# First feed-forward projection of a two-block model by seven half products per unit in place of eight

## The chip, the cores and the metric

The kernel runs on one core of one Trainium2 chip. The metric is the device time of one execution in microseconds (us): the median of three timed runs. One further execution was recorded by the hardware profiler; all rows below are from it.

## What is computed

Two model blocks and a final norm over 512 tokens of width 1024, in float32. The change touches the feed-forward part of the first block alone:

```
h2 = rmsnorm(x, norm_ffn)                       # 512 x 1024
gate, up = split(h2 @ w_ffn_in, 2)              # w_ffn_in 1024 x 5632, so 2816 columns each
x = x + (silu(gate) * up) @ w_ffn_out           # w_ffn_out 2816 x 1024
```

Beside it runs a small product `silu(c) @ w_ada` (1024 x 3072) whose 24 column tiles ("ada tiles") are worked off one per unit; its result is used only later, in the second block.

## The kernel before, in words

Everything is kept transposed: 128 features on the partitions, the 512 tokens along the free dimension. Each float32 factor is split into a high part that TensorE takes in its fast float32 form (`hhi`, `whi`, `ahi`) and a remainder (`hlo`, `wlo`, `alo`); each product of two 128-blocks is then three matmuls, high·high, high·low and low·high.

The first feed-forward projection is worked in 22 units (the constant `FT`). A unit is 128 gate columns and the 128 up columns that belong to them, a weight block of 1024 x 256. Four engines and the SyncE queue (SP) work on it:

- SP loads the raw weights of a unit in two transfers of 512 KB (lines 577, 578) into one of two slots of `raw`, when the slot's remainder has been made, and one ada tile of 512 KB (line 616).
- ScalarE (ACT) makes `whi` for the whole unit by one copy of 128x2048 (line 470), when TensorE has finished the unit that used the slot before.
- VectorE (DVE) makes `wlo` by one subtraction of 128x2048 (line 1291) in these units. GpSimd (POOL), which does the same subtraction elsewhere (line 474), does only the first of them and then waits for the next projection.
- TensorE (PE) computes the gate tile and the up tile (lines 496 to 498): 8 blocks of the contraction x 3 matmuls of 512 columns, each tile in one of the four PSUM banks `acc`. Then one small matmul for the ada tile (line 2325).
- DVE multiplies the gate tile by the token norm (line 1600), ACT takes the sigmoid (line 941), DVE multiplies by gate and by up (lines 1602, 1606), ACT rounds to `ahi` (line 944), DVE subtracts to `alo` (line 1609). DVE also multiplies an ada tile by `silu(c)` (line 1583, 128x1024) and folds it by three additions of 512, 256 and 128 elements (lines 1586 to 1590).

Each engine has its own list of instructions, worked strictly in the order written; the order between engines is set by semaphores. Loops over the units are written with the unit before or after interleaved. The stage in front is the output projection of the first mixer (`U_OUT`, eight tiles k = 0 to 7), in which DVE adds the tile to `xres` (line 1572), ACT squares it (line 697) and makes `hhi` (line 931), and DVE adds up the squares (line 1316) and makes `hlo` (line 1575). POOL makes the `wlo` of these units. The stage behind is the second feed-forward projection (`U_FOUT`), 11 blocks of the contraction per tile.

## Time and profile before

| | |
|---|---|
| median of 3 runs | 1326.63 us (1326.61 to 1326.68) |
| the profiled execution, its time | 1326.1 us |
| its span in the trace | 1324.3 us |
| granted TensorE clock, mean | 0.999 of full speed |

The profiled execution's own time is 1.8 us more than its span (what lies ahead of the first and behind the last instruction) and 0.5 us under the median of the runs. A row of the trace gives the start in us, the duration in us, the engine, the line, the operation, and written tile <- read tiles with partitions x elements. A matmul's duration is its latency; matmuls overlap, so their pace is read from the distance of their starts.

### The profile page before, as it was taken

Reading aid. Unit: us, or ns where it says so; the run is one execution under the profiler, and the core shown is the slowest. Engines: PE = TensorE matmul, PEld = TensorE weight load, DVE = VectorE, ACT = ScalarE, POOL = GpSimd, SP = SyncE. Lnnn points to the kernel's source line nnn. Section 1 sums busy time; section 2 is a strip of 40 time slices with the busy share of each in tenths; the row PEclk is TensorE's granted clock in tenths of the full one; section 3 lists DMA queues with packets and bytes.
Section 4 is the critical chain, followed back from the end, with each engine's and each line's share of the span. In section 5 each row is a group of like instructions: output and inputs, shape, how many; then the busy total and the mean of one; then the engine's idle time right before and its main releaser. Section 6 shows DMA issues by size and latency. Waiting matters only on the chain.

```text
span 1324.3 us, 21028 instructions
## 1 busy us (share of the span) xinstructions
PE 1313.0 (99%) x8137; PEld 1090.3 (82%) x8137; DVE 720.1 (54%) x1293; ACT 574.8 (43%) x797; POOL 338.3 (26%) x95
## 2 busy tenths in 40 slices
PE   8999999999999999999999999999999999999997
PEld 6888989888888888888888888777788888888886
DVE  4643241664556766666744480222397778845336
ACT  5745263462344222222223252555665565654333
POOL 6421222225333000000134304422211112124441
PEclk9999999999999999999999999999999999999999
DMA  6332323224235455555432343333223222323321
GB/s 189 96 96 64 95 64 91 74 75 159 96 96 137 142 138 144 138 141 139 123 109 88 109 106 109 93 100 90 63 65 88 73 65 67 95 66 102 119 96 64
DMA packets 199637, 134.55 MB, mean 102 GB/s; under 512 B 5719, under 2 KB 190920, under 8 KB 199574
## 3 DMA queue, kind: packets, MB, share of 16 engines
q1 hardware_dynamic: 198342, 131.41, 34.1%
q10 hardware_dynamic: 848, 1.60, 0.3%
q8 instruction: 47, 0.77, 0.3%
q0 software_dynamic: 384, 0.64, 0.2%
q14 instruction: 16, 0.13, 0.0%
HBM read 131.51 MB, written 2.12 MB: 101 GB/s over the span
## 4 chain that ended last, share of the span: by engine, by line
PE 98%; DVE 1%; ACT 0%; DMA 0%; issue 0%; ACTq 0%; DVEq 0%
PE acc L496 22%; PE acc L498 22%; PE acc L497 22%; PE acc L505 3%; PE acc L507 3%; PE acc L506 3%; PE acc L520 1%; PE acc L519 1%; PE acc L521 1%; PE acc L2648 1%; PE acc L2647 1%; PE acc L2646 1%; PE acc L2501 1%; PE acc L2503 1%; PE acc L2502 1%; PE mid L2546 1%
## 5 line engine op out<-in xcount | busy, mean ns | idle before, releaser
L474 POOL TENSOR_TENSOR wlo<-raw,whi 128x2048 fp32r<-128x2048 f32 (+1 forms) x74 | 323.2, 4369 | 947.1 <-ACT whi L470 947.1
L496 PE MATMUL acc<-hhi,whi 128*128 128x512 f32 x896 | 353.4, 394 | 0.0
L497 PE MATMUL acc<-hlo,whi 128*128 128x512 f32 x896 | 349.0, 389 | 0.0
L498 PE MATMUL acc<-hhi,wlo 128*128 128x512 f32 x896 | 348.9, 389 | 0.0
L470 ACT ACTIVATE whi<-raw 128x2048 fp32r<-128x2048 f32 (+1 forms) x108 | 200.0, 1851 | 106.8 <-PE acc L498 90.3
L498 PEld LDWEIGHTS acc<-hhi,wlo 128*128 128x128 f32 x896 | 168.2, 188 | 35.5
L496 PEld LDWEIGHTS acc<-hhi,whi 128*128 128x128 f32 x896 | 168.3, 188 | 34.5 <-issue 0.9
L497 PEld LDWEIGHTS acc<-hlo,whi 128*128 128x128 f32 x896 | 168.4, 188 | 33.7 <-issue 0.2
L1291 DVE TENSOR_TENSOR wlo<-raw,whi 128x2048 fp32r<-128x2048 f32 (+1 forms) x34 | 76.5, 2249 | 22.8 <-ACT whi L470 22.8
L505 PE MATMUL acc<-hhi,whi 128*128 128x512 f32 x160 | 65.4, 409 | 0.0
L496 PE MATMUL acc<-ahi,whi 128*128 128x512 f32 x165 | 64.4, 390 | 0.0
L941 ACT ACTIVATE fsg<-fsg 128x512 f32<-128x512 f32 x22 | 13.9, 632 | 116.0 <-DVE fsg L1600 116.0
L498 PE MATMUL acc<-ahi,wlo 128*128 128x512 f32 x165 | 64.2, 389 | 0.0
L497 PE MATMUL acc<-alo,whi 128*128 128x512 f32 x165 | 64.2, 389 | 0.0
L507 PE MATMUL acc<-hhi,wlo 128*128 128x512 f32 x160 | 62.6, 391 | 0.0
L506 PE MATMUL acc<-hlo,whi 128*128 128x512 f32 x160 | 62.4, 390 | 0.0
L505 PEld LDWEIGHTS acc<-hhi,whi 128*128 128x128 f32 x160 | 30.0, 188 | 9.1 <-issue 3.5
L519 PE MATMUL acc<-whi,hhi 128*128 128x256 f32 x128 | 37.0, 289 | 0.0
L497 PEld LDWEIGHTS acc<-alo,whi 128*128 128x128 f32 x165 | 31.0, 188 | 6.4
L498 PEld LDWEIGHTS acc<-ahi,wlo 128*128 128x128 f32 x165 | 31.0, 188 | 6.4
L496 PEld LDWEIGHTS acc<-ahi,whi 128*128 128x128 f32 x165 | 31.0, 188 | 6.4
L521 PE MATMUL acc<-whi,hlo 128*128 128x256 f32 x128 | 36.2, 283 | 0.0
(421 smaller groups left out, 2303.4 us busy)
## 6 DMA issues: line engine op xcount, KB each, us to landing
raw<-in_w_in_dram SPq DMA_DIRECT2D x56, 512.0 KB
raw<-in_w_in_dram SPq DMA_DIRECT2D x26, 1024.0 KB
raw<-in_w_ffn_in_dram SPq DMA_DIRECT2D x44, 512.0 KB
ada<-in_w_ada_dram SPq DMA_DIRECT2D x24, 512.0 KB, 3.8
raw<-in_w_ffn_out_dram SPq DMA_DIRECT2D x16, 704.0 KB
raw<-in_w_out_dram SPq DMA_DIRECT2D x8, 1024.0 KB
xnat<-in_x_dram SPq DMA_DIRECT2D x8, 512.0 KB, 6.0
raw<-in_w_branch_gla_dram SPq DMA_DIRECT2D x4, 1024.0 KB
```

The lines of the kernel that those rows point to most:

```text
L470: nc.scalar.activation(whi[:, slot, 0:n], raw[:, slot, 0:n], ACT.Copy).then_inc(s_unit_hi, 1)
L474: nc.gpsimd.tensor_tensor(wlo[:, slot, 0:n], raw[:, slot, 0:n], whi[:, slot, 0:n].bitcast(f32), ALU.subtract).then_inc(s_unit_lo, 1)
L496: nc.tensor.matmul(acc[bank][:, :], h, xh[:, k, :], start=(k == 0), stop=False)
L497: nc.tensor.matmul(acc[bank][:, :], h, xl[:, k, :], start=False, stop=False)
L498: last = nc.tensor.matmul(acc[bank][:, :], lo, xh[:, k, :], start=False, stop=(k == nk - 1))
L505: nc.tensor.matmul(acc[bank][:, :], whi[:, slot, ws], hhi[:, k, :], start=(k == 0), stop=False)
L506: nc.tensor.matmul(acc[bank][:, :], whi[:, slot, ws], hlo[:, k, :], start=False, stop=False)
L507: last = nc.tensor.matmul(acc[bank][:, :], wlo[:, slot, ws], hhi[:, k, :], start=False, stop=(k == KT - 1))
L519: nc.tensor.matmul(o, xh[:, k, xs], h, start=(k == 0), stop=False)
L521: last = nc.tensor.matmul(o, xl[:, k, xs], h, start=False, stop=(k == KT - 1))
L941: A(fsg[:, j, :], fsg[:, j, :], ACT.Sigmoid).then_inc(s_f_sig, 1)
L1291: V.tensor_tensor(wlo[:, slot, 0:n], raw[:, slot, 0:n], whi[:, slot, 0:n].bitcast(f32), ALU.subtract)\
```

## The change

A unit's weights A (contraction 1024 x 256 columns) and the tokens B (1024 x 512) are each cut in four: A by halves of the contraction (512 each) and by gate or up, B by halves of the contraction and by halves of the tokens (256 each). The four quarters of the result then come from seven products of half size (Winograd's form of Strassen's method) and additions, in place of eight:

- P1 and P2 are products of plain quarters, P5, P6, P7 and P3 use the weight sums S1 to S4, P5, P6, P7 and P4 the token differences T1 to T4.
- The token differences are made once, in the output projection's stage; S1 to S4 (four additions of 128x512) are made by DVE for each unit.
- ACT makes seven blocks of `whi` of 128x512 per unit (`block_hi`), POOL seven blocks of `wlo` of 128x512 (`block_lo`), all of them on POOL now. Each block has one buffer: it is made anew once PE has used it for the unit before.
- PE makes per product 4 blocks of the contraction x 3 matmuls of 256 columns.
- DVE puts the quarters together by five additions of 256 columns out of PSUM (`comb_*`); ACT copies two products out of PSUM (`p6_out`, `gate_out`).
- The multiplication of the ada tile moves from DVE (one of 1024) to ACT (eight of 128, `ada_mul`).
- The activations are no longer split as they come: they are kept in float32 (`fa`), and `ahi` and `alo` are made at the end of the stage (`a_hi` on ACT, `a_low` on DVE).
- The load of a unit waits until POOL has made the last remainder of the unit two before.

The core of the diff. On VectorE, the sums, the additions out of PSUM (`comb_v` and `comb_w` stand for the five), and the order of a unit:

```diff
+            def weight_sums(v, slot):
...
+                dve.wait_ge(s_unit_in[slot], fin_loaded(v, slot))
...
+                V.tensor_tensor(s1, a21, a22, ALU.add).then_inc(s_w_sum, 1)
+                V.tensor_tensor(s3, a11, a21, ALU.subtract).then_inc(s_w_sum, 1)
+                dve.wait_ge(s_w_sum, v * 4 + (W_SUM0 + S1 + 1))
+                V.tensor_tensor(s2, s1, a11, ALU.subtract).then_inc(s_w_sum, 1)
+            def last_sum(v, slot):
+                if not (isinstance(v, int) and v < 2):
+                    dve.wait_ge(s_w_lo, v * 7 + W_LO0)
+                dve.wait_ge(s_w_sum, v * 4 + (W_SUM0 + S2 + 1))
+                V.tensor_tensor(by_k(s_block(v, S4)), w_part(slot, 0, 1), by_k(s_block(v, S2)), ALU.subtract)\
+                    .then_inc(s_w_sum, 1)
...
+            def comb_v(v):
+                dve.wait_ge(*handed_on(v, R6))
+                V.tensor_tensor(fv[:, :], fc6[:, :], acc[R1][:, 0:H], ALU.add).then_inc(s_comb, 1)
+            def comb_w(v):
+                dve.wait_ge(s_prod, prod_done(v, P7))
+                dve.wait_ge(s_comb, v * 4 + (COMB0 + 1))
+                V.tensor_tensor(fw[:, :], fv[:, :], acc[R7][:, 0:H], ALU.add).then_inc(s_comb, 1)
...
+                V.tensor_tensor(fn[:, :], fgate[:, :], nrs[:, :], ALU.mult).then_inc(s_f_norm, 1)
...
+                V.tensor_tensor(fup[:, :], fgate[:, :], fup[:, :], ALU.mult).then_inc(s_comb, 1)
...
+                V.tensor_tensor(cols(fa, v), fup[:, :], fn[:, :], ALU.mult).then_inc(s_f_a, 1)
...
+            def gate_up(v, j, sums=True):
+                comb_12(v - 1)
+                gate_norm(v - 1)
+                if sums:
+                    weight_sums(v + 1, 1 - j)
+                gate_times_up(v - 1)
+                activated(v - 1)
+                comb_v(v)
+                if sums:
+                    last_sum(v + 1, 1 - j)
+                comb_w(v)
+                comb_22(v)
+                ada_sum(v, j)
+                comb_21(v)
```

The three lines between are `gate_norm`, `gate_times_up` and `activated`; `activated` waits for ACT's sigmoid. `comb_12` waits for P3 of its unit, `comb_22` for P5, `comb_21` for P4; each reads one SBUF tile and one PSUM bank. On ScalarE, GpSimd, TensorE and SyncE:

```diff
+            def gate_up(v, j):
+                block_hi(v, j, P3)
+                gate_sigmoid(v - 1)
+                block_hi(v + 1, 1 - j, P1)
+                p6_out(v)
+                block_hi(v + 1, 1 - j, P6)
+                ada_mul(v, j, 0, 2)
+                block_hi(v + 1, 1 - j, P7)
+                ada_mul(v, j, 2, 5)
+                block_hi(v + 1, 1 - j, P5)
+                ada_mul(v, j, 5, 8)
+                gate_out(v)
+                block_hi(v + 1, 1 - j, P2)
+                block_hi(v + 1, 1 - j, P4)
...
+            def block_lo(v, slot, m):
+                pool.wait_ge(s_w_hi, v * 7 + (W_HI0 + m + 1))
+                nc.gpsimd.tensor_tensor(by_k(w_block(wlo, m)), w_source(v, slot, m),
+                                        by_k(w_block(whi, m)).bitcast(f32), ALU.subtract).then_inc(s_w_lo, 1)
...
+                pe.wait_ge(s_w_lo, v * 7 + (W_LO0 + m + 1))
...
+                    mm(o, w_hi[:, ws], xh, start=(m in (P1, P6, P7, P5) and k == 0), stop=False, skip_group_check=True)
+                    mm(o, w_hi[:, ws], xl, start=False, stop=False, skip_group_check=True)
+                    last = mm(o, w_lo[:, ws], xh, start=False, stop=(k == KT // 2 - 1), skip_group_check=True)
...
+                    if m in (P1, P6, P7, P5):
+                        pe.wait_ge(*handed_on(v - 1, R_OF[m]))
+                    else:
+                        pe.wait_ge(s_comb, v * 4 + (COMB0 + {P2: 1, P4: 2, P3: 3}[m]))
...
+            def gate_up_load(i, j):
+                sp.wait_ge(s_w_lo, i * 14 + ((j - 1) * 7 + W_LO0))
```

So P2 waits for `comb_v`, P4 for `comb_w`, P3 for `comb_22` of its own unit, and P1, P6, P7, P5 for the bank to be handed on by the unit before (P5 by `comb_12`, P7 by `comb_21`). POOL and PE take the products in the order P1, P6, P7, P5, P2, P4, P3; PE takes the first unit as P1, P5, P6, P7, P2, P4, P3. In the stage in front, on VectorE, behind the addition of a tile k of 4 and more (a tile below 4 has one difference of 256 and two remainders of 256):

```diff
+                    V.tensor_tensor(t3, h2[:, LATE], h1[:, LATE], ALU.subtract).then_inc(s_t, 1)
+                    dve.wait_ge(s_t, done + 1)
+                    V.tensor_tensor(t2, t3, h1[:, EARLY], ALU.add).then_inc(s_t, 1)
+                    dve.wait_ge(s_t, done + 2)
+                    V.tensor_tensor(t4, h2[:, EARLY], t2, ALU.subtract).then_inc(s_t, 1)
+                    dve.wait_ge(s_norm_hi, nth(1) + k + 1)
+                    V.tensor_tensor(hlo[:, k, :], h2, hhi[:, k, :].bitcast(f32), ALU.subtract).then_inc(s_norm_lo, 1)
+                    dve.wait_ge(s_t_hi, T_HI0 + k + 1)
+                    V.tensor_tensor(t_lo[:, :, n, :], t_full[:, :, n, :], t_hi[:, :, n, :].bitcast(f32),
+                                    ALU.subtract).then_inc(s_t_lo, 1)
                 norm_add(0, k)
...
+                if k == 5:
+                    dve.wait_ge(s_x_tr, 2 * KT)
+                    weight_sums(0, 0)
+                    last_sum(0, 0)
```

## Rows read from the trace of the kernel before

**Rows 1.** The page: busy time of the engines, and the chain that ended last.

```profile
PE 1313.0 (99%) x8137; PEld 1090.3 (82%) x8137; DVE 720.1 (54%) x1293; ACT 574.8 (43%) x797; POOL 338.3 (26%) x95
...
PE 98%; DVE 1%; ACT 0%; DMA 0%; issue 0%; ACTq 0%; DVEq 0%
```

**Rows 2.** Windows, 20 units of the projection (columns in the first line).

```profile
core 0: us, PE busy (x) PEld busy (x) DVE busy (x) ACT busy (x) POOL busy (x), PEclk, DMA share, GB/s
426.00:645.00 219.00, 219.00 (x984) 181.69 (x984) 148.95 (x181) 62.16 (x60) 0.00 (x0) 1.00 0.51 142
```

**Rows 3.** Timeline of PE: first and last of ten matmuls of 512 columns in a row.

```profile
429.75 0.39 PE L498 MATMUL acc<-hhi,wlo 128*128 128x512 f32 x1
...
431.79 0.39 PE L498 MATMUL acc<-hhi,wlo 128*128 128x512 f32 x1
```

**Rows 4.** Timeline of SP: the ada loads of units three apart, issued after PE's ada matmul.

```profile
437.23 0.37 SPq L616 DMA_DIRECT2D ada<-in_w_ada_dram  x1
...
470.62 0.37 SPq L616 DMA_DIRECT2D ada<-in_w_ada_dram  x1
```

**Rows 5.** Timeline of PE: first and last of fourteen matmuls of 256 columns in a row.

```profile
99.33 0.28 PE L520 MATMUL acc<-wlo,hhi 128*128 128x256 f32 x1
...
100.89 0.28 PE L521 MATMUL acc<-whi,hlo 128*128 128x256 f32 x1
```

**Rows 6.** Timeline of ACT: one instruction each of 512, 256 and 128 elements.

```profile
367.33 0.63 ACT L697 ACTIVATE nsq<-xres 128x512 f32<-128x512 f32 x1 [6.09 <-DVE xres L1572]
...
768.65 0.42 ACT L718 ACTIVATE nsq<-nsq 128x256 f32<-128x256 f32 x1
...
848.10 0.39 ACT L1040 ACTIVATE apr<-apr,amax 128x128 f32<-128x128 f32 x1
```

**Rows 7.** Timeline of POOL: undisturbed subtractions of 1024, 2048 and 1408 elements.

```profile
20.25 2.35 POOL L1991 TENSOR_TENSOR wup<-wup,wup 32x1024 fp32r<-32x1024 f32 x1
...
348.60 4.61 POOL L474 TENSOR_TENSOR wlo<-raw,whi 128x2048 fp32r<-128x2048 f32 x1 [6.26 <-ACT whi L470]
...
673.13 3.22 POOL L474 TENSOR_TENSOR wlo<-raw,whi 128x1408 fp32r<-128x1408 f32 x1 [4.74 <-ACT whi L470]
```

**Rows 8.** The tile `ada`: DVE's three foldings (ns, min/median/max), and the page's row of its loads.

```profile
L1586 DVE TENSOR_TENSOR ada<-ada x24: 691/692/3593, 412.2 to 658.3; 128x512 f32<-128x512 f32 x24
L1588 DVE TENSOR_TENSOR ada<-ada x24: 424/425/427, 412.9 to 661.9; 128x256 f32<-128x256 f32 x24
L1590 DVE TENSOR_TENSOR ada<-ada x24: 291/292/294, 413.4 to 662.4; 128x128 f32<-128x128 f32 x24
...
ada<-in_w_ada_dram SPq DMA_DIRECT2D x24, 512.0 KB, 3.8
```

**Rows 9.** Timeline of DVE while POOL works from 348.60 to 353.21.

```profile
350.07 0.69 DVE L1560 TENSOR_TENSOR sig_ga<-sig_ga,acc 128x512 f32<-128x512 f32 x1 [2.63 <-PE acc L498]
350.80 2.97 DVE L1563 TENSOR_TENSOR sig_ga<-sig_ga,gbm 128x512 f32<-128x512 f32 x1
```

**Rows 10.** Timelines of DVE and POOL where DVE was working first.

```profile
294.19 4.89 DVE L1549 TENSOR_TENSOR olo<-o_all,ohi 128x512 fp32r<-128x512 f32 x8
...
297.30 4.03 POOL L2006 TENSOR_TENSOR pwlo<-pwraw,pwhi 128x1024 fp32r<-128x1024 f32 x1 [5.39 <-ACT pwhi L896]
...
657.02 1.22 DVE L1583 TENSOR_TENSOR ada<-ada,small 128x1024 f32<-128x1024 f32 x1
...
657.63 3.69 POOL L474 TENSOR_TENSOR wlo<-raw,whi 128x1408 fp32r<-128x1408 f32 x1 [235.41 <-ACT whi L470]
```

**Rows 11.** Windows (columns as in rows 2): PE stands still for a microsecond.

```profile
12.00:15.00 3.00, 1.97 (x18) 1.76 (x17) 1.59 (x3) 2.38 (x5) 3.00 (x7) 1.00 0.86 148
```

**Rows 12.** Timelines of DVE and POOL in the stage in front: additions of tiles 4 and 7.

```profile
384.62 4.62 POOL L474 TENSOR_TENSOR wlo<-raw,whi 128x2048 fp32r<-128x2048 f32 x1 [5.93 <-ACT whi L470]
...
385.43 0.69 DVE L1572 TENSOR_TENSOR xres<-xres,acc 128x512 f32<-128x512 f32 x1 [2.87 <-PE acc L498]
...
402.64 0.69 DVE L1572 TENSOR_TENSOR xres<-xres,acc 128x512 f32<-128x512 f32 x1 [1.12 <-PE acc L498]
```

More of the change, by code:

```diff
@@ new lines, in _ @@
+            comb_v(0)
+            weight_sums(1, 1)
+            comb_w(0)
+            last_sum(1, 1)
+            comb_22(0)
+            comb_21(0)
+            ada_sum(0, 0)
+            gate_up(1, 1)
+            with dve.Fori(1, FT // 2 - 1) as i:
+                gate_up(i * 2, 0)
+                gate_up(i * 2 + 1, 1)
+            gate_up(FT - 2, 0)
+            v = FT - 1
+            comb_12(v - 1)
+            gate_norm(v - 1)
+            a_low(0)
+            a_low(1)
+            gate_times_up(v - 1)
@@ new lines, in _ @@
+            activated(v - 1)
+            comb_v(v)
+            a_low(2)
+            comb_w(v)
+            a_low(3)
+            a_low(4)
+            comb_22(v)
+            dve.wait_ge(s_unit_hi, U_FOUT + 1)
+            V.tensor_tensor(wlo[:, 0, 0:FT // 2 * P], raw[:, 0, 0:FT // 2 * P], whi[:, 0, 0:FT // 2 * P].bitcast(f32),
+                            ALU.subtract).then_inc(s_unit_lo, FT + 1)
+            a_low(5)
+            comb_21(v)
+            ada_sum(v, 1)
+            a_low(6)
@@ L1618, in _ @@
+            comb_12(v)
+            gate_norm(v)
+            a_low(7)
+            gate_times_up(v)
+            a_low(8)
+            a_low(9)
+            activated(v)
+            for k in range(10, FT):
+                a_low(k)
             V.tensor_tensor(nrs[:, :], nrs[:, :], nrs[:, :], ALU.mult).then_inc(s_f_norm, 1)
@@ L2351, in ffn_out @@
-                tile(U_FOUT, j, j % 2, 0, 4, i, nk=half, ncol=P, xh=ahi[:, ks, :], xl=alo[:, ks, :])
+                b, _, free = TL(U_FOUT, j, 4, i)
+                pe.wait_ge(s_acc_free[b], free)
+                for k in range(half):
+                    n, ws = j % 2 * half + k, slice(k * P, (k + 1) * P)
+                    if first and j < 2:
+                        pe.wait_ge(s_f_lo, n + 1)
+                    mm(acc[b][:, :], whi[:, j % 2, ws], ahi[n][:, :], start=(k == 0), stop=False)
+                    mm(acc[b][:, :], whi[:, j % 2, ws], alo[:, n, :], start=False, stop=False)
+                    last = mm(acc[b][:, :], wlo[:, j % 2, ws], ahi[n][:, :], start=False, stop=(k == half - 1))
@@ L2353, in _ @@
+                last.then_inc(s_acc_full, 2 * FT + 1 if first and j == 0 else 1)
+                if first and j == 0:
+                    ada_tile(FT - 1, 1)
             for j in range(4):
```

339 lines of the change are left out of this document (252 added, 87 removed).

## The prediction

> **What bounds the kernel now.** I read the page's busy times and its chain first: TensorE is busy for 99% of the span and 98% of the chain that ended last is PE, while POOL is busy for 26% [rows 1]. So a change is worth what it does to PE's list, until another engine keeps PE waiting. The windows of the projection itself come next: over 219 us PE is never idle, the granted clock is 1.00, DVE is busy for 149 us, ACT for 62, and POOL does nothing at all [rows 2]. Two timelines give the pace. Ten matmuls of 512 columns start within 2.04 us, so one takes 2.04 / 9 = 0.227 us [rows 3]; and the ada loads that follow PE's ada matmul stand 33.39 us apart for three units, 11.13 us per unit [rows 4]. That is 48 x 0.227 = 10.88 us and 0.25 us for the ada matmul: PE's list and nothing else.
>
> **What PE gains.** Fourteen matmuls of 256 columns start within 1.56 us: 0.120 us each [rows 5], where half of 0.227 would be 0.113. A product is 12 of them, 1.44 us; seven are 10.08 us, with the ada matmul 10.33 us. So PE's own list gets shorter by 0.80 us per unit, 17.6 us over 22 units: 7.3% of the unit, not the eighth that seven for eight suggests. This is got only if the other engines deliver a unit's seven blocks in 10.33 us.
>
> **What the others get, each by itself.** ACT: seven blocks and the sigmoid of 512 (0.63 each), two copies of 256 (0.42), eight of 128 (0.39 at most) [rows 6]: 8 x 0.63 + 2 x 0.42 + 8 x 0.39 = 9.0 us, which fits under 10.33 us. POOL: undisturbed, 2048 elements take 4.61 us and 1408 take 3.22 [rows 7], 2.17 ns per element and 0.16 us fixed; this gives 2.38 for 1024 where the row shows 2.35. So 512 take 1.27 us and seven 8.9 us, which fits too. DVE: seven instructions of 512 at 0.69, the three foldings at 0.69, 0.42 and 0.29 [rows 8], five additions of 256 out of PSUM, taken at the 256 folding's 0.42: 8.3 us, which fits. The removed 2048 subtraction and the ada multiplication cost nothing before, since PE covered them.
>
> **What DVE and POOL get together.** This decides. While POOL subtracts from 348.60 to 353.21 [rows 7], a DVE addition with one operand in PSUM takes its usual 0.69 us, but the next one, with both operands in SBUF, takes 2.97 us and ends at 353.77, 0.56 us behind POOL's end [rows 9]: it waited for the whole of POOL's instruction. It holds the other way round: POOL's 1408 elements take 3.69 us in place of 3.22 when they meet a DVE instruction of that kind; they end 3.08 us behind its end, 0.14 us less than alone [rows 10]. So the two kinds exclude each other. The kernel before has POOL idle in this stage and never pays; the new one puts POOL in it for most of the time. Per unit, the excluded work is, on POOL, seven blocks, each 1.27 - 0.14 = 1.13 us behind a DVE instruction; on DVE, all with two SBUF operands, four weight sums, `gate_norm`, `gate_times_up`, `activated` and the first folding at 0.56 us, and the smaller foldings at 0.42 - 0.13 = 0.29 and 0.29 - 0.13 = 0.16. That is 7.91 + 4.48 + 0.45 = 12.84 us; where two of POOL's blocks follow each other the second costs 1.27, so I take **13.0 us per unit**. Only the five `comb_*` go on beside POOL. Bounds: with all of POOL's fixed 0.16 us hidden and DVE's foldings beside the gaps, about 12.0; with no overlap at all 8.9 + 5.5 + 0.7 = 15.1. I stay near the lower end because rows 9 and 10 are this very pair of instructions.
>
> Walked through in order, a unit agrees. When P3 of unit v-1 ends, DVE does `comb_12`, `gate_norm`, three sums, `gate_times_up`, `activated` and `comb_v`, and P2 of unit v waits for the last; meanwhile PE has P1, P6, P7, P5 and the ada matmul, 6.01 us. DVE alone would need 5.0. But DVE comes late, since the foldings of the unit before alternate with POOL's P6, P7 and P5; `gate_norm` then waits for a POOL block, and one more slips in ahead of `activated`, which must wait for `gate_times_up`. `comb_v` comes 7.1 us after P3, and PE waits 1.1 us. Next `last_sum` waits for POOL's P3 block, loses the turn to the P1 block behind it, and holds up `comb_w`, and P4 waits 1.5 us. 10.33 + 1.1 + 1.5 = 12.9. PE stands still twice per unit; a stop of 1.0 us left the granted clock at 1.00 [rows 11], so I add nothing for the clock.
>
> The load of a unit is released by POOL's last block of the unit two before, in this walk 7.8 us ahead of the sums that need it. One load of 512 KB lands 3.8 us after its issue [rows 8]; two, sharing the queue, lie between 5 and 8 us. I take it as covered; without that cover each missing microsecond is a microsecond per unit.
>
> **Start.** From tile 4 on, each tile's DVE work is one chain: addition 0.69, ACT's scaled copy 0.63, three differences that wait for each other 3 x 0.42, ACT's high parts of 768 elements some 0.9 (between its 512 and 1408), their remainder 0.95, the norm's addition 0.69, with the hand-overs 5.5 us. Four tiles take 22 us, the sums for unit 0 2.4, the wait for POOL's 384.62 block 2.4, and four of POOL's first blocks between them 4.5: from 385.43 on [rows 12] the last difference is ready near 416. PE ends the stage in front at 402.6 [rows 12], has P1 and P5 to do, and then stands before the last block of P6. After it come 0.4 us of P6, four products (5.8) and the norm's matmuls (0.9): unit 0 ends near 423 in place of 402.6 + 10.9 + 0.9 = 414.4. I put down **+8 us** (3 to 12).
>
> **End.** `a_hi` and `a_low` take 0.63 and 0.61 us per block, and PE uses one per 3 x 0.227 = 0.68 us; ten of 22 lie in the last unit. I put down **+1 us** (0 to 4).
>
> **The sum.** 21 units x (13.0 - 11.13) = 39.3; with 8 and 1 it is +48 us. On the profiled execution's 1326.1 us, 0.5 us under the median, that gives **1374 us**.
>
> **Rivals.** (1) *The lock doesn't bind*: pieces of 512 slip past each other, and PE's list counts. Then 1326.1 - 17.6, with 3 us at the start and 1 at the end: 1312 us. For it: every engine fits into 10.33 us by itself. Against it: each meeting in the trace cost the later one the rest of the earlier one [rows 9, 10]. It decides where the sum of both falls under 10.33 us, and it stands at 12.84. 7%. (2) *They take turns strictly*. In rows 10 DVE's eight instructions follow each other every 0.61 us, and POOL, begun at 297.30, took 4.03 us in place of 2.38: it let two DVE instructions pass that began after it, at 297.85 and 298.46. I therefore let DVE's runs go ahead of POOL. If every DVE instruction is followed by a POOL block instead, the six on the way to `comb_v` cost 6 x 0.56 + 5 x 1.13 + 2 x 0.42 = 9.9 us against PE's 6.0, a unit is 14.2 us, and the time 1326.1 + 21 x 3.07 + 9 = 1400 us. 20%. (3) *More overlap than counted*, the lower bound of 12.0 us with a start of 5: 1326.1 + 18 + 6 = 1350 us. 10%. (4) *The loads come late* by 1 us: 1374 + 21 = 1395 us. 5%.
>
> The Trainium skill, "SBUF — State Buffer", section "SBUF: two separate sides", speaks against this change: a VectorE instruction with two SBUF inputs and a GpSimd instruction that reads SBUF exclude each other for the whole of an instruction, and the one that starts first has it. The trace agrees on the exclusion; on the order it differs, since at 297.30 the one that waited was passed twice, and strict order of arrival would bring the time of rival (2).
>
> **How the numbers follow.** The forecast has 58%, from 1362 to 1386 (period and start within their likely bounds). The range of 1345 to 1403 takes in rivals (3) and (4) and the nearer half of (2), and leaves out (1). A measurement of this kernel can tell about 0.2%, 2.7 us, from no change. Faster is rival (1), 7%; within 0.2% needs a unit of about 10.7 us, 2%; slower 91%.
>
> **What would show it.** Right: POOL's blocks of 512 and DVE's two-operand instructions never overlap but for some 0.15 us at the seam, the sum of both fills the unit of 13 us, PE is idle ahead of P2 and P4 with DVE named as releaser, PE's matmuls still start every 0.12 us at clock 1.00, and unit 0 stands before P6. Wrong: units of under 11 us; DVE two-operand instructions of 0.69 us in the midst of a POOL block; PE waiting mostly for POOL's `wlo` or for loads; a granted clock under 1.00 in the stage.

## Result and profile after

The changed kernel takes 1404.74 us (median of four runs, 1403.32 to 1406.25) where the kernel before takes 1326.62 us: a ratio of 1.0591, interval 1.0578 to 1.0603. It is slower, as forecast, but the forecast of 1374 us was 30.7 us too low, and the time lies 1.7 us above the range. The profiled execution took 1403.32 us, with a span of 1401.5 us and a mean granted clock of 0.978.

The page first: busy times, the granted clock in 40 slices, and the chain that ended last (answers to rows 1).

```profile
PE 1326.2 (95%) x8929; PEld 1135.9 (81%) x8929; DVE 846.8 (60%) x1471; ACT 698.8 (50%) x1181; POOL 559.8 (40%) x247
...
PEclk9999999999988999999999999999999999999999
...
PE 76%; DVE 11%; issue 9%; ACT 2%; DVEq 1%; POOL 0%; DMA 0%; SPq 0%; ACTq 0%; POOLq 0%
```

PE is busy for 95% of a longer span, POOL's 338.3 us have become 559.8, and only 76% of the chain is PE's: 11% is now DVE's. The slices with a clock of 8 are the start of the stage, from 385 us on. The windows of the stage itself (columns as in rows 2):

```profile
440.00:700.00 260.00, 217.88 (x1653) 212.12 (x1651) 235.69 (x288) 147.01 (x348) 202.77 (x134) 0.94 0.42 115
```

Over 260 us PE stands still for 42 us, DVE is at work or held for 236 of them and POOL for 203, and the granted clock is 0.94. In rows 2 PE never stood, POOL did nothing and the clock was 1.00.

**One unit.** Timeline of DVE from gate_norm (L1832) over the three sums (L1748 to L1751), gate_times_up (L1837) and activated (L1842) to comb_v (L1808):

```profile
541.65 1.05 DVE L1832 TENSOR_TENSOR fn<-fgate,nrs 128x512 f32<-128x512 f32 x1
542.62 0.68 DVE L1748 TENSOR_TENSOR fs<-raw 128x512 f32<-128x512 f32 x1
543.22 0.68 DVE L1749 TENSOR_TENSOR fs<-raw 128x512 f32<-128x512 f32 x1
543.82 0.68 DVE L1751 TENSOR_TENSOR fs<-fs,raw 128x512 f32<-128x512 f32 x1
544.43 1.79 DVE L1837 TENSOR_TENSOR fup<-fgate,fup 128x512 f32<-128x512 f32 x1
546.36 1.52 DVE L1842 TENSOR_TENSOR fa<-fup,fn 128x512 f32 x1
547.81 0.41 DVE L1808 TENSOR_TENSOR fv<-fc,acc 128x256 f32<-128x256 f32 x1
```

Timeline of POOL, its blocks of the same stretch (the last row holds three):

```profile
540.85 1.30 POOL L2304 TENSOR_TENSOR wlo<-fs,whi 128x512 fp32r<-128x512 f32 x1
543.96 1.70 POOL L2304 TENSOR_TENSOR wlo<-raw,whi 128x512 fp32r<-128x512 f32 x1 [1.81 <-ACT whi L947]
545.63 5.08 POOL L2304 TENSOR_TENSOR wlo<-fs,whi 128x512 fp32r<-128x512 f32 x3
```

Timeline of PE, the first matmul of P2:

```profile
548.35 0.49 PE L2651 MATMUL acc<-hhi,whi 128*128 128x256 f32 x1 [2.27 <-DVE fv L1808]
```

Three kinds of rows stand here. The sums take 0.68 us each while POOL waits for its next block. gate_times_up takes 1.79 us: POOL's block that began at 543.96 got its turn behind the third sum and ended at 545.66, and gate_times_up ends 0.56 us after it. activated meets the next block in the same way, 1.52 us. comb_v, with one operand in PSUM, takes its 0.41 us beside any block. PE waits 2.27 us for it. The distance to comb_v of the unit before (534.74) is 13.07 us, where the prediction had 13.0.

**The clock.** Timeline of PE behind the same wait two units earlier:

```profile
521.00 0.46 PE L2651 MATMUL acc<-hhi,whi 128*128 128x256 f32 x1 [2.27 <-DVE fv L1808]
...
521.26 0.42 PE L2652 MATMUL acc<-hlo,whi 128*128 128x256 f32 x1
...
524.46 0.34 PE L2652 MATMUL acc<-t_lo,whi 128*128 128x256 f32 x1
...
524.64 0.28 PE L2653 MATMUL acc<-t_hi,wlo 128*128 128x256 f32 x1
...
524.76 0.28 PE L2651 MATMUL acc<-t_hi,whi 128*128 128x256 f32 x1
```

From 521.00 to 524.46 there are 17 matmuls of 256 columns, 0.216 us apart; from 524.64 on they are 0.120 us apart as in rows 5. So after standing 2.27 us PE came back at the lower of its two levels (1.2 of 2.4 GHz) and gave 17 matmuls at it. The Trainium skill, "TensorE: Matmul & The Clock Gate", section "Part 1: The HAM clock gate (the "warmup" mystery)", says that the gate on the array's clock is set by how busy TensorE has been recently, 1.2 GHz when idle and 2.4 GHz when busy; the trace agrees, with 0.216 us behind the stop and 0.120 us later. Windows of the unit between the two waits and of the next (columns as in rows 2):

```profile
534.00:548.00 14.00, 10.80 (x86) 10.40 (x86) 13.71 (x17) 9.37 (x25) 11.68 (x9) 1.00 0.54 147
548.00:562.00 14.00, 12.04 (x86) 11.84 (x86) 11.73 (x15) 6.62 (x16) 10.13 (x8) 0.88 0.36 102
```

It happens in about every second unit: behind nine of the 19 stops from unit 2 on the matmuls come at the lower level. Of the 19 distances of comb_v between units 2 and 21, ten are 13.05 to 13.18 us and eight are 14.13 to 14.40; the last, into unit 21, which has no sums beside it, is 11.73. Seven of the long distances begin with such a stop. The eighth, 14.39 us, comes one unit after one: behind the stop that ends at 575.67 the distance is still 13.15. The ninth stop, which ends at 685.07, has 13.18 us behind it.

**Where the time went, by stage.** By the prediction's own figures PE alone would have comb_v of unit 2 at 430.0 us (402.4, where the projection began before, 0.9 for the norm, two units of 10.33, and 6.0 us up to P2), needs 19 x 10.33 = 196.3 us to comb_v of unit 21, and 680.3 us from there to the end (676.0 from the first matmul of the second projection at 648.33 before, and 4.3 for P2, P4 and P3). This is 1306.6 us, the span before less 17.6. What each stage takes beyond that, in us. The forecast is put in the same terms: unit 0 to 423, 13.0 us for unit 1 and 7.1 up to comb_v give the start, 19 x 13.0 the units, and the end is what is left of 1374 less 1.8 us.

| | start, to comb_v of unit 2 | 19 units | end | span |
|---|---|---|---|---|
| forecast | 13.1 | 50.7 | 1.8 | 1372.2 |
| changed kernel | 22.9 | 60.3 | 11.8 | 1401.5 |
| e1 clock kept | 26.0 | 52.0 | 12.8 | 1397.4 |
| e2 small blocks | 13.0 | 0.0 | 11.2 | 1330.8 |
| e3b small sums | 19.5 | 20.8 | 11.0 | 1357.9 |
| e4b gate in PSUM | 20.4 | 29.3 | 10.5 | 1366.8 |
| e5 order at the end | 23.4 | 62.9 | 5.8 | 1398.6 |
| e6 start | 25.0 | 61.3 | 11.7 | 1404.6 |
| e7 start again | 20.9 | 60.4 | 12.1 | 1400.0 |
| e8 all parts | 19.0 | 22.5 | 5.1 | 1353.2 |
| e9 comb_v earlier | 19.9 | 15.9 | 5.0 | 1347.3 |
| e10 order again | 12.7 | 14.4 | 7.0 | 1340.7 |
| e11 first sum earlier | 13.0 | 7.5 | 6.7 | 1333.8 |

Three terms of about 10 us each are missing from the forecast: at the start, in the units, at the end. A row is one profiled execution; e2, e3b, e5, e6 and e7 were executed that once, the others four times, and the four times of the changed kernel lie 2.9 us apart. Lists that are the same in both took 22.9 and 23.4 us at the start and 60.3 and 62.9 in the units (changed kernel and e5), so a difference of 2 us in the units says nothing.

**The start.** Timeline of PE, its three longest waits up to unit 1:

```profile
412.85 0.58 PE L2651 MATMUL acc<-hhi,whi 128*128 128x256 f32 x1 [7.30 <-DVE xres L1764]
...
427.32 0.39 PE L2651 MATMUL acc<-hhi,whi 128*128 128x256 f32 x1 [1.18 <-ACT fgate L1046]
...
433.16 0.59 PE L2623 MATMUL mid<-one_col,ada 128*128 128x1 f32 x2 [4.14 <-DVE ada L1804]
```

Timeline of DVE, one difference of the stage in front and the first fold of an ada tile:

```profile
388.52 4.31 DVE L1779 TENSOR_TENSOR t_full<-h_second,h_first 128x256 f32<-128x256 f32 x1 [1.66 <-ACT h_second L1028]
...
430.68 0.69 DVE L1800 TENSOR_TENSOR ada<-ada 128x512 f32<-128x512 f32 x1 [5.51 <-ACT ada L1060]
```

The product that stands 7.30 us is P5: the twelve matmuls of P1 start from 403.89 to 405.27, but the PSUM bank that P5 is to write holds tile 7 of the stage in front until DVE has added it. (The prediction let PE stand later, ahead of the last block of P6.) Unit 0 still ends not far from the forecast (P3 at about 426 us, forecast 423). Unit 1 is what was left out: 1.18 us for gate_out of unit 0, which ACT does behind the norm's table load, then 4.14 us for the first ada tile, whose fold DVE began at 430.68 after 5.51 us of waiting for ACT. From comb_v of unit 0 to that of unit 1 it is 20.58 us. The 388.52 row is the lock in the stage in front: a difference of 256 columns held for 4.31 us by a POOL block of 2048 (387.96 to 392.55). The stops cost the clock here as well. Windows of the start (columns as in rows 2):

```profile
410.00:420.00 10.00, 7.15 (x37) 7.15 (x38) 7.13 (x12) 6.30 (x11) 4.68 (x4) 0.56 0.19 54
...
430.00:440.00 10.00, 6.84 (x35) 6.84 (x36) 9.02 (x12) 5.90 (x13) 4.80 (x5) 0.66 0.53 141
```

Behind the stops of 7.30 and 4.14 us PE's matmuls come 0.213 us apart up to 418.77 and up to 439.2; how much of the 9.8 us this makes was not taken apart.

**The end.** Timeline of PE, its two longest waits:

```profile
721.07 0.50 PE L2684 MATMUL acc<-ahi,whi 128*128 128x512 f32 x1 [1.72 <-DVE alo L1846]
...
738.72 0.80 PE L2684 MATMUL acc<-ahi,whi 128*128 128x512 f32 x1 [4.80 <-POOL wlo L543]
```

Timeline of ACT ahead of the second of them:

```profile
732.76 1.28 ACT L1145 ACT_TABLE_LOAD   x1
734.05 1.38 ACT L539 ACTIVATE whi<-raw 128x1408 fp32r<-128x1408 f32 x1
736.16 1.38 ACT L539 ACTIVATE whi<-raw 128x1408 fp32r<-128x1408 f32 x1 [0.74 <-DMA raw<-in_w_ffn_out_dram]
```

PE waits 4.80 us for the remainder of the second projection's third block. POOL begins it only at 735.50, because ACT makes the high part (L539, 734.05) behind all of a_hi, two ada multiplications and a table load.

### The profile page after: what moved, and what is told of

The parts are those of the page before. It is cut to its first block, busy times and chain, and to the rows that moved or that the text cites. A ratio compares the mean times of both kernels' runs of the same rounds, so it can differ in the third digit from the quotient of the medians.

```text
span 1401.5 us, 24026 instructions
## 1 busy us (share of the span) xinstructions
PE 1326.2 (95%) x8929; PEld 1135.9 (81%) x8929; DVE 846.8 (60%) x1471; ACT 698.8 (50%) x1181; POOL 559.8 (40%) x247
## 4 chain that ended last, share of the span: by engine, by line
PE 76%; DVE 11%; issue 9%; ACT 2%; DVEq 1%; POOL 0%; DMA 0%; SPq 0%; ACTq 0%; POOLq 0%
PE acc L565 12%; PE acc L567 12%; PE acc L566 12%; PE acc L574 3%; PE acc L576 3%; PE acc L575 3%; PE acc L2684 2%; PE acc L2686 2%; PE acc L2685 2%; PE acc L2651 2%; DVE fs L1748 2%; PE acc L2652 2%; PE acc L2653 2%; DVE fup L1837 1%; DVE ada L1802 1%
## 5 line engine op out<-in xcount | busy, mean ns | idle before, releaser
L565 PE MATMUL acc<-hhi,whi 128*128 128x512 f32 x560 | 220.3, 393 | 0.0
L567 PE MATMUL acc<-hhi,wlo 128*128 128x512 f32 x560 | 218.1, 389 | 0.0
L566 PE MATMUL acc<-hlo,whi 128*128 128x512 f32 x560 | 218.0, 389 | 0.0
L539 ACT ACTIVATE whi<-raw 128x2048 fp32r<-128x2048 f32 (+1 forms) x84 | 154.6, 1841 | 97.4 <-PE acc L2686 62.9
L2651 PE MATMUL acc<-hhi,whi 128*128 128x256 f32 x352 | 107.9, 306 | 51.6 <-DVE fv L1808 43.1
L2304 POOL TENSOR_TENSOR wlo<-fs,whi 128x512 fp32r<-128x512 f32 x84 | 132.4, 1595 | 24.6 <-ACT whi L947 23.2
L2304 POOL TENSOR_TENSOR wlo<-raw,whi 128x512 fp32r<-128x512 f32 x66 | 95.2, 1446 | 56.1 <-ACT whi L947 54.2
L2652 PE MATMUL acc<-hlo,whi 128*128 128x256 f32 x352 | 104.9, 298 | 0.0
L2653 PE MATMUL acc<-hhi,wlo 128*128 128x256 f32 x352 | 104.7, 297 | 0.0
L2651 PE MATMUL acc<-t_hi,whi 128*128 128x256 f32 x264 | 80.8, 306 | 0.7 <-DVE fw L1813 0.7
L2652 PE MATMUL acc<-t_lo,whi 128*128 128x256 f32 x264 | 77.5, 294 | 0.0
```

The costliest lines, as they stand in the source:

```text
L539: nc.scalar.activation(whi[:, slot, 0:n], raw[:, slot, 0:n], ACT.Copy).then_inc(s_unit_hi, 1)
L565: nc.tensor.matmul(acc[bank][:, :], h, xh[:, k, :], start=(k == 0), stop=False)
L566: nc.tensor.matmul(acc[bank][:, :], h, xl[:, k, :], start=False, stop=False)
L567: last = nc.tensor.matmul(acc[bank][:, :], lo, xh[:, k, :], start=False, stop=(k == nk - 1))
L2304: nc.gpsimd.tensor_tensor(by_k(w_block(wlo, m)), w_source(v, slot, m), by_k(w_block(whi, m)).bitcast(f32), ALU.subtract).then_inc(s_w_lo, 1)
L2651: mm(o, w_hi[:, ws], xh, start=(m in (P1, P6, P7, P5) and k == 0), stop=False, skip_group_check=True)
```

## Experiments

**e1: the units at full clock.** Twelve small matmuls are added ahead of PE's wait for comb_v.

```diff
+                        if m == P2 and order is not FIRST_ORDER:
+                            keep_clock(M[0], 12)
                         pe.wait_ge(s_comb, v * 4 + (COMB0 + {P2: 1, P4: 2, P3: 3}[m]))
```

> PE gets 12 small matmuls into an unused bank (about 0.17 us each) ahead of its wait for comb_v in every unit but the first; nothing else changes. Theory (the units of 14.2 us are units of 13.06 us in which the granted clock fell after the 2.5 us wait): every unit takes about 13.06 us, some nine units get 1.2 us shorter, 1391 to 1398 us in place of 1404.7, granted clock 1.00 from unit 2 on. Rival (the long units come from another order of DVE's and POOL's turns): the long units stay, and the time is 1402 to 1410 us.

Measured: 1396.92 us (1.0529, interval 1.0512 to 1.0547), as the theory had it; the rival is out. Windows of the stage:

```profile
440.00:700.00 260.00, 259.99 (x2181) 257.95 (x2180) 251.17 (x296) 149.74 (x354) 211.63 (x138) 1.00 0.42 116
```

The clock is 1.00 over the whole stretch, and the distances of comb_v from unit 2 on are 13.06 to 13.42 us up to the last (11.83), with no 14.2 among them. The clock costs 8.3 us in the 19 units (60.3 to 52.0 in the table; the start of the profiled execution took 3.1 us more, and the medians differ by 7.8 us). PE's busy time here counts the fillers.

**e2: POOL's blocks made short.** POOL subtracts 8 of every 128 columns; the other remainders are left as they are.

```diff
-                nc.gpsimd.tensor_tensor(by_k(w_block(wlo, m)), w_source(v, slot, m),
-                                        by_k(w_block(whi, m)).bitcast(f32), ALU.subtract).then_inc(s_w_lo, 1)
+                nc.gpsimd.tensor_tensor(by_k(w_block(wlo, m))[:, :, 0:8], w_source(v, slot, m)[:, :, 0:8],
+                                        by_k(w_block(whi, m)).bitcast(f32)[:, :, 0:8], ALU.subtract).then_inc(s_w_lo, 1)
```

> POOL subtracts only 8 of each 128 columns of a block, so wlo is left mostly undone; every instruction and wait stays. Theory (POOL's and DVE's instructions exclude each other and their sum is the unit): DVE's two-operand instructions fall back to 0.69 us, the unit falls to PE's 10.3 to 10.6 us, and the time to 1325 to 1342 us. Rival (DVE's own list with its hand-overs, ACT or the loads hold the unit): the unit stays above 12 us and the time above 1365 us.

Measured: 1332.61 us. Windows over 200 us:

```profile
440.00:640.00 200.00, 200.00 (x1671) 200.00 (x1671) 150.18 (x291) 150.52 (x353) 55.88 (x133) 1.00 0.56 152
```

PE never stands, and comb_v comes every 10.30 us: PE's own list, forecast at 10.33. Timeline of DVE in e2, gate_times_up and activated:

```profile
503.26 0.73 DVE L1837 TENSOR_TENSOR fup<-fgate,fup 128x512 f32<-128x512 f32 x1
504.15 0.69 DVE L1842 TENSOR_TENSOR fa<-fup,fn 128x512 f32 x1
```

In these units all of DVE's instructions of 512 with both operands in SBUF take 0.68 to 0.74 us again. So all that the units lose is lost to the length of POOL's blocks. The start loses 9.9 us less too, with the same lists. Even so the kernel is 6 us over the one before, because start (13.0) and end (11.2) take more than the 17.6 us that PE saves.

**e3b: the sums made short.** In units 3 to 20 the four weight sums are made for 8 of every 128 columns and left out for the rest.

```diff
+            def sm(v, t):
+                return t if isinstance(v, int) else t[:, :, 0:8]
...
-                V.tensor_tensor(s1, a21, a22, ALU.add).then_inc(s_w_sum, 1)
+                V.tensor_tensor(sm(v, s1), sm(v, a21), sm(v, a22), ALU.add).then_inc(s_w_sum, 1)
```

> The four weight sums of 18 of the 22 units (3 to 20) are made for 8 of every 128 columns alone; POOL's blocks, the order of all lists and the number of instructions stay. Theory (the sum of the excluded work sets the unit): four times some 0.5 us leave the sum of 12.84 us, so a unit takes 10.7 to 11.3 us in place of 13.06, PE's waits ahead of P2 fall under 0.8 us, the granted clock stays at 1.00 there, and the time is 1350 to 1368 us. Rival (turns count, not lengths: a short sum still waits for a whole block of POOL): the unit falls only by what DVE itself is busy, it stays over 12 us and the time over 1375 us.

Measured: 1359.66 us; comb_v every 11.26 us, PE waits 0.71 us for it, both as the theory had them. It is the lengths on both sides that count, and turns alone do not hold the unit over 12 us.

**e4b: three of DVE's instructions get an operand in PSUM.** comb_12, which writes the same bank as ACT's gate_out, waits for it now.

```diff
+        fgate, fsig = M[0], M[1]
...
-                A(fn[:, :], fn[:, :], ACT.Sigmoid).then_inc(s_f_sig, 1)
+                A(fsig[:, :], fn[:, :], ACT.Sigmoid).then_inc(s_f_sig, 1)
...
-                V.tensor_tensor(cols(fa, v), fup[:, :], fn[:, :], ALU.mult).then_inc(s_f_a, 1)
+                V.tensor_tensor(cols(fa, v), fup[:, :], fsig[:, :], ALU.mult).then_inc(s_f_a, 1)
```

> The gate tile and the sigmoid's result are kept in two PSUM banks in place of SBUF, so that gate_norm, gate_times_up and activated have one SBUF and one PSUM operand each; nothing else changes. Theory (only instructions with both operands in SBUF are excluded): three times 0.56 us leave the sum, gate_norm, gate_times_up and activated take about 0.7 us each also in the midst of a POOL block, the unit is 11.2 to 11.8 us in place of 13.06, the granted clock stays higher since PE waits less, and the time is 1355 to 1375 us. Rival (any VectorE instruction that writes or reads one SBUF tensor of 512 elements meets POOL, or the unit is bound by the order of the weight sums): the unit stays over 12.5 us and the time over 1385 us.

Measured: 1368.44 us (1.0319, interval 1.0301 to 1.0336); the time is in the expected range, and a unit takes 11.83 us, just over it. Groups of DVE by line in the changed kernel (activated, gate_times_up, gate_norm: busy time, mean ns of one):

```profile
L1842 DVE TENSOR_TENSOR fa<-fup,fn 128x512 f32 (+1 forms) x19 | 29.6, 1555 | 2.8 <-DVE fup L1837 0.2
...
L1837 DVE TENSOR_TENSOR fup<-fgate,fup 128x512 f32<-128x512 f32 x18 | 21.1, 1170 | 0.0
...
L1832 DVE TENSOR_TENSOR fn<-fgate,nrs 128x512 f32<-128x512 f32 x18 | 15.7, 873 | 0.7
```

and the same three in e4b (gate_norm, activated, gate_times_up):

```profile
L1834 DVE TENSOR_TENSOR fn<-mid,nrs 128x512 f32<-128x512 f32 x17 | 11.7, 691 | 0.7
...
L1844 DVE TENSOR_TENSOR fa<-fup,mid 128x512 f32 x16 | 11.0, 689 | 2.4
...
L1839 DVE TENSOR_TENSOR fup<-mid,fup 128x512 f32<-128x512 f32 x16 | 10.9, 683 | 0.0
```

Means of 1555, 1170 and 873 ns became 683 to 691: these instructions no longer meet POOL. The Trainium skill, "SBUF — State Buffer", section "SBUF: two separate sides", names two SBUF inputs of a VectorE instruction as one of the things that make it exclude a GpSimd instruction that reads SBUF; here the trace agrees, on the very same operations. The sum of the excluded work falls to 12.84 - 3 x 0.56 = 11.16 us, and the unit stands 0.67 us above it.

**e5: the order at the end.**

```diff
             ada_load(FT, 0)
-            ada_load(FT + 1, 1)
             ffn_out_load(0, 2)
+            ada_load(FT + 1, 1)
...
+            ffn_out_split(0, 1)
+            ada_mul(FT, 0, 0, 8)
+            ada_mul(FT + 1, 1, 0, 8)
             nc.scalar.preload_act_table_set(LN_EXP)
```

> Only the order at the end of the stage: SP issues the load of the third block of the second projection ahead of the last ada load, ACT makes that block's high part ahead of the two last ada multiplications and the table load, and these follow it. Theory (the end costs some 9 us more than forecast because this block's remainder comes late): units and start stay, PE's wait of 4.80 us for POOL's wlo falls under 1 us, the clock in the ten microseconds behind it is higher, and the time is 1397 to 1401 us. Rival (POOL's block is late anyway, since it meets DVE's a_low under the same exclusion): the wait stays over 3 us and the time over 1402 us.

Measured: 1400.45 us; the end falls from 11.8 to 5.8 us. PE still waits, but 1.58 us in place of 4.80, and the clock is 1.00 from 720 to 750 us where it was 0.81 to 0.85. Timeline of PE in e5:

```profile
737.49 0.50 PE L2685 MATMUL acc<-ahi,whi 128*128 128x512 f32 x1 [1.58 <-POOL wlo L543]
```

Timeline of POOL, the block it waits for:

```profile
731.80 5.63 POOL L543 TENSOR_TENSOR wlo<-raw,whi 128x1408 fp32r<-128x1408 f32 x1 [8.81 <-ACT whi L539]
```

Timeline of DVE, its run of a_low:

```profile
726.47 7.30 DVE L1847 TENSOR_TENSOR alo<-fa,ahi 128x512 fp32r<-128x512 f32 x12
```

POOL's block begins at 731.80 and takes 5.63 us in place of 3.22: it ends 3.1 us behind the end (734.38) of the one instruction that follows DVE's run of twelve a_low. The run, one instruction every 0.6 us, was not broken for it. So the rival of this experiment holds for the rest of the wait, which was to fall under 1 us by the theory; the time is the theory's. Of the 6.0 us, 3.2 are this wait; that the rest is the clock is likely but was not shown apart.

**e6 and e7: the start.** In e6 DVE adds tile 7 ahead of the rest of tile 6's chain, comb_w of unit 0 comes ahead of the sums, gate_out of unit 0 ahead of the table load, and PE takes the first ada tile behind P5 of unit 1.

```diff
                     V.tensor_tensor(t4, h2[:, EARLY], t2, ALU.subtract).then_inc(s_t, 1)
+                    if k == KT - 2:
+                        tile_out(KT - 1)
...
+            gate_out(0)
             norm_rs(0)
-            gate_out(0)
```

> Only the order at the start of the stage: DVE adds tile 7 of the stage in front before the rest of tile 6's chain, makes comb_w of unit 0 ahead of the sums for unit 1, ACT copies unit 0's gate quarter out ahead of the norm's table load, and PE takes the first ada tile behind P5 of unit 1 in place of P1. Theory (the start is late because P1 lacks its bank until tile 7 is added, and unit 1 stands for the ada tile): comb_v of unit 2, at 452.88 us, comes at 445 to 449 us, and the time is 1396 to 1401 us. Rival (the last token remainder at 416.8 us sets the start): comb_v of unit 2 comes less than 2 us earlier, time over 1402 us.

Measured: 1406.41 us, comb_v of unit 2 at 455.02: later by 2 us, the theory missed, and the numbers are the rival's. (The bank that tile 7 holds is P5's, as shown above, and not P1's.) PE's wait for tile 7 falls from 7.30 to 4.83 us, but P6 now stands 2.10 us for the last token remainder, at 417.68, as the rival had it. Then P5 of unit 1 waits 3.71 us for the bank that comb_12 of unit 0 hands on, and comb_12 stands behind the ada fold in DVE's list. e7 adds two edits:

```diff
                 gate_norm(v - 1)
+                if isinstance(v, int) and v == 1:
+                    ada_sum(0, 0)
...
+                for q in range(4):
+                    c = slice(q * L, (q + 1) * L)
+                    part = nc.gpsimd.tensor_tensor(wlo[:, u % 2, c], raw[:, u % 2, c],
+                                                   whi[:, u % 2, c].bitcast(f32), ALU.subtract)
```

> The start once more, with the cause moved: in e6 P5 of unit 1 stood for comb_12 of unit 0, which lies behind the first ada tile's folding in DVE's list, and that waits for ACT. Here DVE folds the first ada tile behind gate_norm of unit 0, and POOL makes the remainders of the four units of the stage in front in four instructions of 512 each in place of one of 2048, so that a difference of DVE that meets one waits for 512 elements and not for 2048; the other moves of e6 stay. Theory (start late through two 4.3 us meetings with POOL in DVE's chain and through the ada tile): the differences that took 4.31 us take under 1.9, comb_v of unit 2, at 452.88 us in the changed kernel, comes at 441 to 447 us, and the time is 1393 to 1400 us. Rival (the chain between DVE and ACT of the last tiles sets the start, whatever POOL does): comb_v of unit 2 comes after 449 us and the time is over 1401 us.

Measured: 1401.81 us, comb_v of unit 2 at 450.89. Two microseconds were gained, not six: by the numbers the rival, although DVE's differences now take 1.50 us at most, as the theory had it. The rows show a third cause. Timeline of PE in e7:

```profile
432.39 0.38 PE L2637 MATMUL mid<-one_col,ada 128*128 128x1 f32 x2 [1.89 <-DVE ada L1810]
...
437.00 0.58 PE L2665 MATMUL acc<-hhi,whi 128*128 128x256 f32 x1 [4.22 <-DVE fv L1814]
```

The wait for the ada tile fell from 4.14 to 1.89 us, but P2 now waits 4.22 us for comb_v of unit 1, which comes behind that fold. The wait only changed its name.

**e8: all parts in one.** e4b, e5 and e7, and half of the ada tile's multiplication goes to PSUM, so that the fold has one operand there.

```diff
-                    A(ada[:, slot, k, :], ada[:, slot, k, :], ACT.Copy, scale=silu_c[:, k:k + 1]).then_inc(s_ada_mul, 1)
+                    A(ada[:, slot, k, :] if k < 4 else M[3][:, (k - 4) * P:(k - 3) * P], ada[:, slot, k, :], ACT.Copy,
+                      scale=silu_c[:, k:k + 1]).then_inc(s_ada_mul, 1)
...
+                V.tensor_tensor(w[:, 0:2, :], w[:, 0:2, :], q[:, 0:2, :], ALU.add).then_inc(s_ada_step, 1)
+                V.tensor_tensor(q[:, 2:4, :], w[:, 2:4, :], q[:, 2:4, :], ALU.add).then_inc(s_ada_step, 1)
```

> All that helped in one kernel: gate tile and sigmoid in PSUM (e4b), the order at the end (e5), the start of e7, and half of each ada tile's multiplication written to a PSUM bank, so that its folding becomes five instructions (two of 256, three of 128) with one operand in PSUM each. Theory (sum of the excluded work): 12.84 less 3 x 0.56 less 0.56 + 0.29 + 0.16 is 10.15 us, under PE's 10.33; e4b took 0.66 us more than its sum, so a unit takes 10.4 to 10.9 us, PE hardly waits, and the time is 1322 to 1340 us. Rival (DVE's list, which has then 8.6 us of its own work and waits for PE's products in between, sets the unit): over 11.3 us per unit and over 1345 us.

Measured: 1354.41 us (1.0210, interval 1.0193 to 1.0227), a unit of 11.59 us: over both bounds of the rival, although the excluded work is 10.15 us. One wait per unit is left: P2, 1.05 us for comb_v. The granted clock stays at 1.00 through these stops (470 to 690 us).

**e9 to e11: the order of the lists in the units.** e9: gate_times_up goes ahead of the sums, S2 ahead of S3, comb_v between these two. Besides, the first ada tile is folded later, and PE fills its first two stops with 20 and 10 small matmuls.

```diff
+                gate_times_up(v - 1)
                 if sums:
-                    weight_sums(v + 1, 1 - j)
-                gate_times_up(v - 1)
+                    weight_sums(v + 1, 1 - j, between=lambda: comb_v(v))
                 activated(v - 1)
-                comb_v(v)
```

> e8 with DVE's order changed once more: in e8 the one wait left in a unit is P2 for comb_v (1.05 us), which stands behind three weight sums, gate_times_up and activated although its operands are there some 3 us earlier. Here gate_times_up goes ahead of the sums, comb_v stands behind the second sum (S2, now made before S3), the first ada tile is folded behind comb_22 of unit 1, and PE fills its first two stops with 20 and 10 matmuls of 128 columns for the clock. Theory (the excluded work, 10.15 us, is now under PE's 10.33 and only the order is left): a unit takes 10.4 to 10.9 us in place of 11.59, comb_v of unit 2, at 449.0 us in e8, comes at 440 to 446 us, and the time is 1320 to 1336 us, that is about the time of the kernel before. Rival (the exclusion still sets the unit: the sums meet POOL's blocks wherever they stand): over 11.2 us per unit and over 1340 us.

Measured: 1346.81 us (1.0153, interval 1.0136 to 1.0170); 11.06 us per unit, between the two theories, the time in the rival's range, and comb_v of unit 2 at 449.87, a miss. Timeline of SP in e9:

```profile
439.71 0.37 SPq L687 DMA_DIRECT2D ada<-in_w_ada_dram  x1
...
440.34 1.61 SPq L698 DMA_DIRECT2D raw<-in_w_ffn_in_dram  x2
```

Timeline of DVE in e9, the first sum for unit 3:

```profile
447.44 0.69 DVE L1753 TENSOR_TENSOR fs<-raw 128x512 f32<-128x512 f32 x1 [3.53 <-DMA raw<-in_w_ffn_in_dram]
```

The ada load of unit 2 waits for PE's use of the first ada tile, now later; the weights of unit 3 are queued behind it on SP, go out at 440.34, and DVE stands 3.53 us for them. e10 moves the fold behind comb_v of unit 1 and PE's use behind P2, and comb_w ahead of activated. Two more of its edits are not in this diff: ACT copies P6 of unit 1 out earlier, and DVE makes the third block's remainder of the second projection in place of POOL.

```diff
+                def between():
+                    comb_v(v)
+                    if isinstance(v, int) and v == 1:
+                        ada_sum(0, 0)
...
+                comb_w(v)
                 activated(v - 1)
...
-                comb_w(v)
```

> e9 with four moves in the lists: comb_w ahead of activated and last_sum (P4 waited 0.50 us per unit for it), the first ada tile folded behind comb_v of unit 1 and used by PE behind P2 (in e9 it came behind P4, which held up SP's next ada load, and with it the weights of unit 3 queued behind that load, by some 8 us), ACT copies P6 of unit 1 out ahead of the sigmoid's table load, and DVE makes the third block's remainder of the second projection, which POOL could not begin before DVE's run of twelve a_low was over. Theory (order alone, since the excluded work of 10.15 us fits under 10.33): a unit takes 10.4 to 10.7 us in place of 11.06, comb_v of unit 2 comes at 440 to 444 us in place of 449.87, PE's 1.56 us wait at the end is gone, and the time is 1320 to 1333 us: level with the kernel before. Rival (the exclusion sets the unit at some 11 us): over 10.9 us per unit and over 1335 us.

Measured: 1342.55 us (1.0126, interval 1.0109 to 1.0143). The start is what was hoped for (442.67 us, 10.2 us earlier than in the changed kernel), the unit is not: 11.05 to 11.08 us from unit 5 on, so the rival. Nor is the end: PE still waits 1.59 us for a remainder of POOL's, and the end takes 7.0 us in place of 5.0. Timeline of POOL in e10, its P1 block and the three behind it:

```profile
507.12 1.77 POOL L2339 TENSOR_TENSOR wlo<-raw,whi 128x512 fp32r<-128x512 f32 x1
510.18 3.06 POOL L2339 TENSOR_TENSOR wlo<-fs,whi 128x512 fp32r<-128x512 f32 x2 [1.29 <-ACT whi L948]
```

In e11 only S1 goes ahead of gate_norm:

```diff
-                gate_norm(v - 1)
-                gate_times_up(v - 1)
+                def gate():
+                    gate_norm(v - 1)
+                    gate_times_up(v - 1)
...
-                    weight_sums(v + 1, 1 - j, between)
+                    weight_sums(v + 1, 1 - j, between, gate)
```

> e10 with S1 moved ahead of gate_norm and gate_times_up in DVE's list. In e10 POOL stands idle for 1.29 us per unit behind its P1 block, until ACT has the high part of S2, and S2 had lost its turn to that very block; seven blocks of some 1.4 us and this stop are the 11.06 us of a unit. Theory (a ring of POOL's blocks, one turn of DVE and ACT's copy sets the unit, not the sum of all excluded work): with S1 a block earlier, S2 gets the turn ahead of POOL's P1 block, POOL's stop falls under 0.5 us, PE's wait for comb_v (0.50 us) is gone, a unit takes 10.3 to 10.7 us, and the time is 1327 to 1336 us. Rival (the sum of the excluded work still sets the unit, with some 0.1 us lost at each turn): 10.9 us and more per unit, and over 1339 us.

Measured: 1336.25 us (1.0075, interval 1.0058 to 1.0092), 10.66 us per unit: the theory, with the time 0.25 us over its range. The same blocks in POOL's timeline of e11:

```profile
506.83 1.74 POOL L2346 TENSOR_TENSOR wlo<-raw,whi 128x512 fp32r<-128x512 f32 x1
508.53 4.26 POOL L2346 TENSOR_TENSOR wlo<-fs,whi 128x512 fp32r<-128x512 f32 x3
```

In e10 POOL stops for 1.29 us in each unit until ACT has the high part of S2, whose sum had lost its turn to POOL's P1 block; in e11 the sum takes 0.68 us in place of 1.67 and the stop is gone. Windows of e11 over 170 us:

```profile
470.00:640.00 170.00, 170.00 (x1377) 166.20 (x1376) 145.24 (x272) 116.15 (x288) 170.00 (x113) 1.00 0.52 146
```

Now POOL is busy for all of it, and so is PE: a unit is POOL's seven blocks with DVE's turns between them. This is the fastest version that was found. It is still 0.75% behind the kernel before: PE saves 17.6 us, and 7.5 us are lost in the units (2.2 of them in the last distance, 12.86 us), 13.0 at the start and 6.7 at the end.

## Why the prediction was right and wrong

- **PE's gain: right.** 10.33 us per unit forecast, 10.30 measured in e2.
- **The lock: right, and the unit of 13.0 us too.** At full clock a unit takes 13.06 us; without POOL's length (e2) 10.30, without the sums' (e3b) 11.26, with three of DVE's instructions out of it (e4b) 11.83. What was not right is the reading of 12.84 us as the unit itself. It is a floor: the unit stands above it by 0.67 in e4b, by 1.44, 0.9 and 0.5 us in e8, e10 and e11, where the excluded work is the same 10.15 and the order differs (PE's own 10.30 is the higher floor there). That the changed kernel stands only 0.22 us above its own floor could not be read from the sum: that 13.0 came out so well is in part luck. The split was off as well: 1.1 us ahead of P2 and 1.5 ahead of P4 were forecast, 2.2 to 2.3 and almost nothing measured.
- **"I add nothing for the clock": wrong, some 8 us.** The row that it rested on was one stop of 1.0 us; here PE stops once for 2.3 us in nearly every unit, in place of the 1.1 and 1.5 us forecast, and behind nine of the 19 stops the matmuls come at half pace. e1 takes this out and gains 7.8 us by the medians. The row was read rightly for its length: the stops of 1.05 us in e8 leave the clock at 1.00. A granted clock under 1.00 in the stage was one of the prediction's own signs of being wrong; it was 0.94.
- **Start, +8: wrong by 9.8 us.** The step that failed ends with unit 0. Its end at 423 was 3 us too early: PE stands at P5 for tile 7's bank and not ahead of P6's last block. Some 6 us lie in unit 1, which was taken as any other. Its waits follow from lists that were in the diff: the first ada tile's eight multiplications come late on ACT, and comb_12, comb_v and PE's ada matmul stand behind its fold. e10, which moves these among other things, has the start at the 13 us forecast. But e2, with the same lists and short POOL blocks, has it too, and e10 also has fillers for the clock: the lists, the lock and the clock all have a part in these 9.8 us, and which gains how much was not taken apart.
- **End, +1: wrong by 10 us.** The step counted a_hi and a_low against PE's pace and left out what stands behind them: ACT's high part of the next block, SP's load for it, and the clock behind PE's wait. e5 moves the first two and the end falls by 6.0 us; the other 5.8 remain (in e5 1.72 us for a_low, behind a gate_norm that POOL's 1408 block holds for 3.2 us, and 1.58 us for the third block are among them).
- **Loads: right.** In the changed kernel's units DVE waits for no load. e9 shows the price of lost cover, 3.53 us.
- **Rivals.** (1) stands refuted by the 13.06 us, and so does (2): with strict turns it would be 14.2 us. Its 1400 us lies close to the result, but by other causes: its 14.2 us do appear in eight units, but from stops that left the lower clock, and not at all in e1. (3) and (4) did not occur. The range failed because it allowed for the period and the start but gave the clock no room and the end at most 4 us.

## What to carry to other kernels

Where two engines exclude each other, the sum of their work bounds the period from below only; walk their lists in order to see who loses which turn, and look first for an operand that can move to PSUM (e4b: 36 us). A change that makes an engine wait in each round has to be costed with the clock after the wait, and a stop of 1.0 us says nothing of one of 2.3. First and last rounds need a walk of their own, through every list that the change lengthens, up to the first product of the next stage.

## What the runs showed that was not expected

- Why nine stops of 19 cost the clock and the others not stays open. Two stops of nearly the same length, one after the other, left the clock at 1.00 once (2.23 us, up to 535.28) and at the lower level the next time (2.27 us, up to 548.35); units of 13.06 and of 14.2 us follow each other in near alternation.
- A run of twelve DVE instructions that follow each other every 0.6 us keeps a waiting POOL block out for all its length (e5: 5.63 us for 3.22), while inside a unit single blocks and single instructions alternate.
- In e11 PE and POOL are both busy for 100% of a stretch and yet PE's units take 0.36 us more than in e2: busy shares show neither engine waiting; only the pace of the starts does.
